# A two-layer decoder trunk: the routing's rank arithmetic partly moved to PSUM and ScalarE, one U product moved behind the rank sums

### Which function is being tuned?

```python
def peer_ffn(x, w_q, sub_keys, u, v):
    q = (x @ w_q).reshape(b, s, PEER_HEADS, 2, PEER_DQ // 2)          # 8 heads, 2 halves
    sc = jnp.einsum('bshcd,hcnd->bshcn', q, sub_keys)                 # 128 keys per half
    s1, i1 = lax.top_k(sc[..., 0, :], PEER_TOPK)                      # 16 of 128
    s2, i2 = lax.top_k(sc[..., 1, :], PEER_TOPK)
    cand = (s1[..., :, None] + s2[..., None, :]).reshape(...)
    cidx = (i1[..., :, None] * PEER_NKEYS + i2[..., None, :]).reshape(...)
    top_s, pos = lax.top_k(cand, PEER_TOPK)                           # 16 of the sums
    eidx = jnp.take_along_axis(cidx, pos, axis=-1)
    gate = jax.nn.softmax(top_s, axis=-1)
    ...                                                               # gelu(x . u[eidx]) * gate, summed over v[eidx]
```

### Which lines change?

The first halves' best values are copied to PSUM by ScalarE (`values_out`); the candidate sums read them there. The best 16 sums, their positions and three of the arrays of the rank arithmetic lie in PSUM banks 0 to 2. The casts of the indices move ahead of the candidate sums. The zero matmuls that open banks 0 to 3 move behind the wait for the rank one-hots. U product 9 moves behind the rank sums, product 10 between the gate blocks: nine, one, six, one. On VectorE, the low parts of slot 8 move between the two comparisons of L1694, those of slot 9 behind the gates, those of slot 10 between the gate blocks.

```diff
@@ -87,7 +87,7 @@
 NB = SEQ // TB
 LEAD = QP + 1
 EARLY = 8
-AFTER = {1: EARLY + 3, 4: EARLY + 4, 7: EARLY + 5, 10: EARLY + 6, 13: EARLY + 7}
+AFTER = {1: EARLY + 2, 3: EARLY + 3, 5: EARLY + 4, 8: EARLY + 5, 11: EARLY + 6, 13: EARLY + 7}
 assert NB == QP and max(AFTER.values()) == QP - 1
 
 
@@ -302,10 +302,13 @@
         v16 = ar(A_RT, T, HC, TOPK)
         i16 = ar(A_RT + 512, T, HC, TOPK).bitcast(U32)
         i16b = ar(A_RT + 1024, T * HC * TOPK // 2).bitcast(BF16).rearrange("p (c t r h) -> p c t r h", c=2, t=T, r=TOPK)
-        c16 = ar(A_RT + 1536, T, PH, TOPK)
-        p16 = ar(A_RT + 1792, T, PH, TOPK).bitcast(U32)
-        ab16 = ar(A_RT + 2048, 2, T * PH * TOPK).bitcast(U32)
-        step16 = ar(A_RT + 4000, 3, T * PH * TOPK).bitcast(U32)
+        gexp = ar(A_CAND, T, PH, TOPK)
+        n16 = T * PH * TOPK
+        va = bank(0, T, PH, TOPK)
+        p16 = bank(0, T, PH, TOPK, at=n16).bitcast(U32)
+        c16 = bank(1, T, PH, TOPK)
+        shift, low4, used_ = (v.bitcast(U32) for v in (bank(1, n16, at=n16), bank(2, n16), bank(2, n16, at=n16)))
+        first_, scaled = (ar(A_RT + 2048 + k * n16, n16).bitcast(U32) for k in range(2))
         ranks = ar(A_RT + 2560, T * PH * TOPK).bitcast(BF16).rearrange("p (c n) -> p c n", c=2)
         prod = ar(A_EQ, T * PH * TOPK * TOPK).bitcast(BF16).rearrange("p (c r n) -> p c r n", c=2, r=TOPK)
         rout = ar(A_RT + 3072, T, PH * TOPK)
@@ -341,6 +344,7 @@
         gelu_ok, w_ok, acc_ps = sem("gelu_ok"), sem("w_ok"), sem("acc_ps")
         sg_ok, ph_ok, pl_ok = sem("sg_ok"), sem("ph_ok"), sem("pl_ok")
         dve_step, act_step = sem("dve_step"), sem("act_step")
+        v_ok, va_ok = sem("v_ok"), sem("va_ok")
         part_ok, out_st, x_free = sem("part_ok"), sem("out_st"), sem("x_free")
 
         def split_ready(eng, L, n, i=0):
@@ -856,13 +860,13 @@
                 pe.wait_ge(sc_ok, 8 * L + 6)
                 hidden(0, 0, 4)
                 scores(3)
-                for p in range(1, EARLY + 2):
+                for p in range(1, EARLY + 1):
                     hidden(0, p)
 
+                pe.wait_ge(prod_ok, L + 1)
                 for b in range(4):
                     pe.matmul(bank(b, 512), zeros, finite, start=True, stop=False, skip_group_check=True)
 
-                pe.wait_ge(prod_ok, L + 1)
                 pe.wait_ge(sc_ok, 8 * L + 8)
                 for c in range(2):
                     for t in range(T):
@@ -873,7 +877,7 @@
                 for t in range(T):
                     ins = pe.transpose(bank(7, P, at=t * P), rout[:, t, :], ident)
                 ins.then_inc(rout_ps, 1)
-                hidden(0, EARLY + 2)
+                hidden(0, EARLY + 1)
                 pe.wait_ge(rout_dve, L + 1)
                 for n in range(NB):
                     spread(q0 + n, n % 2, n)
@@ -1202,11 +1206,24 @@
                         gelu(i, k, 4)
                         high(L, u_slot(0) + k + 2, i)
 
+                def values_out(g, n):
+
+                    for t in range(T):
+                        act.wait_ge(v_ok, 8 * L + 2 * (g + n - 1) + t + 1)
+                        act.activation(va[:, t, 2 * g:2 * (g + n), :],
+                                       v16[:, t, 4 * g:4 * (g + n), :].rearrange("p (h c) k -> p h c k", c=2)[:, :, 0, :],
+                                       ACT.Copy).then_inc(va_ok, 1)
+
                 scores_out(3)
-                lead(0, range(EARLY - 1))
+                values_out(0, 2)
+                lead(0, range(1))
+                values_out(2, 1)
+                lead(0, range(1, 2))
+                values_out(3, 1)
+                lead(0, range(2, EARLY - 1))
                 act.wait_ge(ge_in, L + 1)
-                act.activation(c16, c16, ACT.Exp).then_inc(ge_ok, 1)
-                lead(0, range(EARLY - 1, EARLY + 3))
+                act.activation(gexp, gexp, ACT.Exp).then_inc(ge_ok, 1)
+                lead(0, range(EARLY - 1, EARLY + 2))
                 act.wait_ge(rout_dve, L + 1)
                 for n in range(NB):
                     gates_out(0, 0, n)
@@ -1628,11 +1645,15 @@
                     for j in range(2):
                         low_half(dve, L, u_slot(p), 0, j, ulo_ok)
 
-                def best16(values, indices, scores):
+                def best16(values, indices, scores, done=None):
 
                     for o in (0, 8):
                         for v, _, s in zip(values, indices, scores):
-                            step(dve.max(v[:, o:o + 8], s))
+                            if o and done and v is values[-1]:
+                                dve.max(v[:, o:o + 8], s).then_inc(v_ok, 1)
+                                dve.wait_ge(v_ok, done)
+                            else:
+                                step(dve.max(v[:, o:o + 8], s))
                         settle()
                         for v, i, s in zip(values, indices, scores):
                             step(dve.max_index(i[:, o:o + 8], v[:, o:o + 8], s))
@@ -1646,9 +1667,14 @@
                     g, t = n // 2, n % 2
                     dve.wait_ge(sc_ok, 8 * L + n + 1)
                     m = range(4 * g, 4 * g + 4)
-                    best16([v16[:, t, j, :] for j in m], [i16[:, t, j, :] for j in m], [sc[:, t, j, :] for j in m])
-
-                first, second = (v16.rearrange("p t (h c) k -> p (t h) c k", c=2)[:, :, c, :] for c in range(2))
+                    best16([v16[:, t, j, :] for j in m], [i16[:, t, j, :] for j in m], [sc[:, t, j, :] for j in m], 8 * L + n + 1)
+
+                for c in range(2):
+                    step(dve.tensor_copy(i16b[:, c].rearrange("p t r h -> p t h r"),
+                                         i16.rearrange("p t (h c) k -> p t h c k", c=2)[:, :, :, c, :]))
+                first = va.rearrange("p t h k -> p (t h) k")
+                second = v16.rearrange("p t (h c) k -> p (t h) c k", c=2)[:, :, 1, :]
+                dve.wait_ge(va_ok, 6 * (L + 1))
                 flat = cand.rearrange("p t h n -> p (t h) n")
                 n_ = T * PH
                 for k in range(STAIR):
@@ -1657,43 +1683,39 @@
                     out_ = flat[:, :, k * TOPK:(k + 1) * TOPK].rearrange("p n (a b) -> p n a b", b=width)
                     step(dve.tensor_tensor(out_, last(a, width), mid(second[:, :, 0:width], 2, rows_), ALU.add))
                 settle()
+                dve.wait_ge(q_ok, N_Q * (L + 1))
                 for t in range(T):
                     m = range(PH)
                     best16([c16[:, t, j, :] for j in m], [p16[:, t, j, :] for j in m], [cand[:, t, j, :] for j in m])
 
                 step(dve.tensor_copy(gden[:, 0, :, :], c16[:, :, :, 0]))
-
                 pos_ = p16.rearrange("p t h k -> p (t h k)")
-                shift, scaled, used_ = (step16[:, k, :] for k in range(3))
                 step(dve.tensor_scalar(shift, pos_, 4, 7, ALU.logical_shift_right, ALU.bitwise_xor))
-                step(dve.tensor_scalar(scaled, pos_, 15, 16, ALU.bitwise_and, ALU.bitwise_or))
-                for c in range(2):
-                    step(dve.tensor_copy(i16b[:, c].rearrange("p t r h -> p t h r"),
-                                         i16.rearrange("p t (h c) k -> p t h c k", c=2)[:, :, :, c, :]))
-                settle()
-                dve.tensor_tensor(c16, c16, last(gden[:, 0, :, :], TOPK), ALU.subtract).then_inc(ge_in, 1)
-                low_lead(EARLY)
-                step(dve.tensor_scalar(scaled, scaled, 2, None, ALU.logical_shift_left))
-                settle()
-                step(dve.tensor_tensor(ab16[:, 0, :], scaled, shift, ALU.logical_shift_right))
-                settle()
-                step(dve.tensor_tensor(used_, ab16[:, 0, :], shift, ALU.logical_shift_left))
+                step(dve.tensor_scalar(low4, pos_, 15, 16, ALU.bitwise_and, ALU.bitwise_or))
+                settle()
+                dve.tensor_tensor(gexp, c16, last(gden[:, 0, :, :], TOPK), ALU.subtract).then_inc(ge_in, 1)
+                step(dve.tensor_scalar(scaled, low4, 2, None, ALU.logical_shift_left))
+                settle()
+                step(dve.tensor_tensor(first_, scaled, shift, ALU.logical_shift_right))
+                settle()
+                step(dve.tensor_tensor(used_, first_, shift, ALU.logical_shift_left))
                 settle()
                 step(dve.tensor_tensor(used_, scaled, used_, ALU.bitwise_xor))
                 settle()
-                step(dve.tensor_scalar(ab16[:, 1, :], used_, 2, 15, ALU.logical_shift_right, ALU.bitwise_and))
-                settle()
-                for c in range(2):
+                step(dve.tensor_scalar(low4, used_, 2, 15, ALU.logical_shift_right, ALU.bitwise_and))
+                settle()
+                for c, v in enumerate((first_, low4)):
                     step(dve.tensor_copy(ranks[:, c].rearrange("p (t k h) -> p t h k", t=T, k=TOPK),
-                                         ab16[:, c].rearrange("p (t h k) -> p t h k", t=T, h=PH)))
-                settle()
-
```

(12 more changed lines are left out.)

### What did one profiled run look like?

The page is one execution under the profiler, slowest core; times in us unless marked ns, Lnnn a source line. Parts: engine busy times, 40 slices in busy tenths (PEclk is TensorE's granted clock), DMA queues, the critical chain, the costliest instruction groups (busy, mean ns, idle before and its releaser), DMA issues.

```text
span 2088.5 us, 41430 instructions
## 1 busy us (share of the span) xinstructions
PE 2034.2 (97%) x15402; PEld 1790.8 (86%) x15410; DVE 1391.9 (67%) x2851; ACT 1003.2 (48%) x1517; POOL 817.9 (39%) x358
## 2 busy tenths in 40 slices
PE   7999998999999999999999999989999999999998
PEld 7989998888888888888898899888888888888887
DVE  6572898997667666444465639989877676655443
ACT  6664443334444444444566644433444444444444
POOL 5636720004434343434555367100043434344444
PEclk9999999999999999999999999999999999999999
DMA  7414442444555554555453144434444555555553
GB/s 263 147 38 166 162 162 102 161 161 181 181 181 182 181 181 181 182 193 188 164 195 127 42 162 162 142 106 159 161 182 180 182 181 182 180 185 195 181 192 111
DMA packets 49214, 342.66 MB, mean 164 GB/s; under 512 B 5840, under 2 KB 6992, under 8 KB 7888
## 3 DMA queue, kind: packets, MB, share of 16 engines
q1 hardware_dynamic: 48672, 337.94, 45.4%
q10 hardware_dynamic: 432, 3.21, 0.4%
HBM read 340.08 MB, written 1.05 MB: 163 GB/s over the span
## 4 chain that ended last, share of the span: by engine, by line
PE 85%; DVE 8%; ACT 3%; issue 2%; POOL 1%; DMA 0%; DVEq 0%; SPq 0%; ACTq 0%; POOLq 0%
PE psum L466 17%; PE psum L835 17%; PE psum L468 17%; PE psum L467 17%; PE psum L837 8%; DVE wl L377 2%; PE psum L809 1%; PE psum L800 1%; POOL wl L377 1%; PE psum L703 1%; ACT wh L365 1%; PE psum L770 1%; DVE arena L1741 1%; PE psum L569 1%; PE psum L567 1%
## 5 line engine op out<-in xcount | busy, mean ns | idle before, releaser
L377 POOL TENSOR_TENSOR wl<-ring,wh 128x1024 fp32r<-128x1024 f32 x336 | 795.7, 2389 | 1228.3 <-ACT wh L365 1228.3
L365 ACT ACTIVATE wh<-ring 128x1024 fp32r<-128x1024 f32 x628 | 643.6, 1047 | 321.3 <-PE psum L468 315.5
L835 PE MATMUL psum<-xx,wh 128*128 128x512 f32 x1504 | 534.1, 398 | 0.0
L837 PE MATMUL psum<-xx,wl 128*128 128x256 f32 x1504 | 418.5, 278 | 0.0
L466 PE MATMUL psum<-wh,Wh 128*128 128x512 f32 (+1 forms) x1056 | 412.8, 391 | 2.6 <-DVE Wl L1785 1.6
L468 PE MATMUL psum<-wh,Wl 128*128 128x512 f32 (+1 forms) x1056 | 408.3, 387 | 0.0
L467 PE MATMUL psum<-wl,Wh 128*128 128x512 f32 (+1 forms) x1056 | 407.7, 386 | 0.0
L377 DVE TENSOR_TENSOR wl<-ring,wh 128x1024 fp32r<-128x1024 f32 x292 | 343.9, 1219 | 61.4 <-ACT wh L365 61.3
L835 PEld LDWEIGHTS psum<-xx,wh 128*128 128x128 f32 x1504 | 282.4, 188 | 63.5
L837 PEld LDWEIGHTS psum<-xx,wl 128*128 128x128 f32 x1504 | 283.1, 188 | 1.1
L466 PE MATMUL psum<-xx,wh 128*128 128x256 f32 (+1 forms) x816 | 235.2, 288 | 3.0 <-DVE wl L377 2.1
(11 more groups left out here) (247 smaller groups left out, 2752.5 us busy)
## 6 DMA issues: line engine op xcount, KB each, us to landing
ring<-stream SPq DMA_DIRECT2D x318, 1024.0 KB, 4.8
arena<-keys ACTq DMA_DIRECT2D x2, 1024.0 KB, 6.5
smr<-rows SPq DMA_DIRECT2D x1, 1090.0 KB, 14.2
smr<-rows ACTq DMA_DIRECT2D x1, 1090.0 KB, 5.2
h<-x SPq DMA_DIRECT2D x2, 512.0 KB, 6.5
out<-h SPq DMA_DIRECT2D x4, 256.0 KB, 2.2
sm<-cols SPq DMA_DIRECT2D x1, 704.0 KB, 10.1
kst<-consts SPq DMA_DIRECT2D x1, 431.5 KB, 9.0
```

Source lines behind the costliest of these rows:

```text
L365: nc.scalar.activation(wh[:, buffer_of(L, n), c], ring[:, (L * SLOTS + n) % RING, c], ACT.Copy).then_inc(hi_ok, 1)
L377: eng.tensor_tensor(wl[:, b, c], ring[:, (L * SLOTS + n) % RING, c], wh[:, b, c].bitcast(F32), ALU.subtract).then_inc(done, 1)
L835: pe.matmul(bank(4 + e, 512), w[0][:, e, k, :], xx[:, k, :, :].rearrange("p a t -> p (a t)"), start=(k == 0), stop=False, skip_group_check ...
L837: ins = pe.matmul(bank(4 + e, SEQ), w[1][:, e, k, :], xh[:, k, :], start=False, stop=(k == DC - 1), skip_group_check=True)
```

### How fast was the old version?

| what | us |
|---|---|
| median of three runs | 2092.11 |
| profiled execution | 2090.3, span 2088.5 |
| TensorE busy | 2034.2 (97%) |
| VectorE busy | 1391.9 (67%) |
| 205 to 295 us (first layer's routing): TensorE, VectorE, GpSimd busy | 89.48, 81.66, 54.76 |
| 295 to 376 us (rank sums, gate blocks): TensorE, VectorE, GpSimd busy | 70.22, 71.95, 0.00 |
| from one GELU of a U product to the next (277.53 to 283.29) | 5.76 |
| L1736, the narrow one-hot of a gate block | 0.421 each |
| L1674, a 128x256 f32 subtraction on VectorE | 0.43 |
| 32 matmuls of one gate block (L800), with nothing to wait for | 0.97 |
| end of the last U product before the rank sums, and their first matmul | 294.6, 297.37 |

### Faster or slower?

The kernel needs nearly the same time, 0.28% less.

The kernel after takes 2085.93 us (median of 11 runs, 2081.93 to 2089.61), the kernel before 2091.77 us beside it (11 runs). The ratio is 0.9972, with a 95% interval of 0.9965 to 0.998: 5.8 us or 0.28% less. The profiled execution of after has a span of 2082.8 us, that of before 2088.5.

What follows compares the result with a forecast made beforehand. TensorE was taken to bound the stretch except where it waits for VectorE, 9.7 us a layer; 0.7 + 4 - 0.5, called about 4.5 us, made 9 us in two layers, hence 2083 us, range 2077 to 2090.

Steps and rivals of the forecast that it cites:

- the gate blocks: Between gate blocks: VectorE bounds groups of three (9.4 us against TensorE's 8.7); 8.0 us of waiting becomes some 4.
- the candidate sums and the shift: VectorE's routing: both held up by GpSimd; with PSUM, sums 6.31 to about 2 us, shift 2.50 to 0.3.
- The chain of VectorE would shorten by 9.4 us, less 1: Before rank one-hots: sums 4.3, shift 2.2, low parts 2.36, copy some 0.5; less perhaps 1 us for slower accesses.
- the shift and the copy: VectorE's chain before the rank one-hots: the shift gives 2.2 us, the copy some 0.5.
- slower accesses: VectorE's chain before the rank one-hots: perhaps 1 us of the shortening is lost.
- the wait for the rank one-hots would fall by 0.7 us: Ahead of the rank sums: one-hots come near 289, so TensorE's wait of 1.7 us falls to about 1.
- the arrival of TensorE: Ahead of the rank sums: without one U product (5.76 us) and zero matmuls, near 288.0 us instead of 294.6.
- ScalarE's copies of the best values to PSUM: In the routing: the copies delay two of ScalarE's roundings, costing TensorE perhaps 0.5 us.
- 0.7 + 4 - 0.5: Sum for a layer: one-hots wait, plus gate blocks, minus ScalarE's copies; given as about 4.5 us.
- The named way to the slow side: In the routing: GpSimd still holds sums and shift, chain shortens 2.4 us, one-hots wait 7; about 2095 us; slower 0.07.

### Why was the prediction right in sign and range, and too large in size?

The forecast was 2083 us with a range of 2077 to 2090; measured were 2085.9. Forecast were 9 us won, measured 5.8.

**Main cause of the outcome.** VectorE builds each gate block and TensorE multiplies it. TensorE's waits for VectorE between the first quarter's gate blocks fell from 8.0 to 4.0 us in the first layer and from 7.1 to 4.0 in the second. Only two blocks fit in the buffers, and the third of three in a row costs TensorE 1.57 us; with a sixth U product between the blocks two such groups are left of four, which is 3.1 us; in the first layer a wait of 0.85 us for the last block went too. Ahead of the rank sums (where TensorE needs VectorE's one-hots of the ranks) 0.9 us a layer was lost. All waits of this stretch together went from 11.3 to 8.2 us and from 11.0 to 8.2, 5.9 us in two layers, and 5.8 were measured.

Neither half of the change moved the median alone: with only the U products and low parts moved the ratio to the kernel before was 0.9999, with only the routing's arithmetic changed (and the low parts placed so that VectorE doesn't stand) 1.0003, with both 0.9972. By the waits each half did win something, 1.8 and 1.1 us a layer. With the order alone the wait in front stood in one piece of 3.9 us, and the U product behind it ran at a lower clock (8.3 and 7.5 us in the two layers instead of 5.8).

**Right in size, wrong in its reason: the gate blocks.** The prediction had VectorE as the limit in groups of three blocks, 9.4 us of work against TensorE's 8.7, and forecast that 8.0 us of waiting become some 4. They became 4.0, also with the order changed alone. But a block takes VectorE 2.15 us and not 2.4, so with its low parts (2.3) a group is 8.8 us of work for VectorE and, with its waits taken off, as much for TensorE, and VectorE itself stood 1.56 us in each group of the kernel before until TensorE had read a block (8.0 us in the stretch from 295 to 376 us). The buffers are the limit there, two deep, and not VectorE's rate: by the prediction's own rates a group of three would wait 0.7 us, and 1.57 were waited before and after. That the size came out is in part luck. A third buffer was not tried, so this reading rests on the timelines.

**Right: the candidate sums and the shift were held by GpSimd, and PSUM frees them.** Forecast were 6.31 to about 2 us and 2.50 to 0.3; measured 1.97 and 0.42. GpSimd's part is shown by what it does to the casts: with its instructions cut to 0.32 us each, the casts of the indices took 1.36 us instead of 3.84. The Trainium skill, page "SBUF — State Buffer", section "SBUF: two separate sides", states the rule: GpSimd and VectorE take turns at one pair of SBUF ports, for whole instructions, when VectorE has two SBUF inputs or runs in a two-port mode. The trace agrees: with one operand in PSUM the same sums ran in 1.75 us while GpSimd was busy (in the kernel with the casts of the indices moved behind the low parts, sums starting at 252.69 us).

**Wrong: the chain of VectorE would shorten by 9.4 us, less 1.** It shortened by 5.5. The prediction had listed the two casts of the indices nowhere, as they were only moved. But they were moved from a place where GpSimd had just ended (1.4 us) to one where it is busy (3.4), 2.0 us lost. That is the step that failed most. The small steps between the sums and the one-hots gave 1.3 us where 1.7 were forecast (2.7 for the shift and the copy, less 1 for slower accesses): a shift or mask of 256 elements that took 0.28 us takes 0.42 with its operand in PSUM, while the steps with two inputs kept 0.42, and a cast of ranks out of PSUM takes 1.57 us where one out of SBUF takes 0.76 with GpSimd's instructions short. The Trainium skill, page "VectorE: DVE Perf Modes", section "Why PSUM operands drop a tier", gives the reason: an operand in PSUM rules out the two-port mode. The rows of the shifts agree, 0.28 against 0.42. The search for the best 16 sums, 0.3 us longer, makes up most of the rest.

Nor would it have helped to place the casts better: with the two casts of the indices moved behind GpSimd's last instruction they took 1.38 us, but two other instructions grew by 2.0 us, and the waits stayed 8.2 us a layer. What VectorE gains before GpSimd is done, near 279 us, is mostly waited off again at the next instruction that needs the ports.

**Wrong: the wait for the rank one-hots would fall by 0.7 us.** It went from 1.7 to 1.9. Besides the chain, the arrival of TensorE was misjudged: it was taken to be 288.0 us, as the zero matmuls (0.8 us) were subtracted from a time (294.6) that was already the one ahead of them; it came at 289.9. With the right arrival the forecast chain would have given no wait at all; the two errors partly cancelled.

**Half right: 0.5 us lost to ScalarE's copies of the best values to PSUM.** The one wait in front went from 0.45 to 0.71 us, so the copies cost 0.3. But the U product ahead of the rank sums now waits 0.4 us for its low parts, which VectorE makes only behind the first comparison; the prediction didn't see that. Together about 0.7.

In the prediction's own terms, a layer: 0.7 + 4 - 0.5 forecast, which is 4.2 us and not the 4.5 that it went on with, so two layers are 8.4 and not 9; -0.2 + 4.0 - 0.7 measured, 3.1 us. The named way to the slow side, PSUM not freeing VectorE from GpSimd, did not occur. With the order alone, where the routing stayed slow, the forecast for that way was 7 us of waiting for the rank one-hots; there were 3.9 us for the low parts of slot 8, a U product that took up to 2.5 us longer behind them, and no wait for the one-hots, which were ready by then.

### What carries over to other kernels?

When two engines alternate over a double buffer, spread the filler work so that no group of the slow engine's items is longer than the buffers are deep; that halved the waits here without any engine doing less. Such a shift takes filler from another place, and pays in full only if the chain it used to cover gets shorter by as much: with the order changed alone the wait in front grew to 3.9 us in one piece, the clock fell behind it, and nothing was left of the gain. An engine that is waited for is not for that the slower one: look whether it stands waiting for a buffer itself, as VectorE did here. When VectorE's instructions are moved, list each with what GpSimd does at its new time, and with what its inputs' makers (here ScalarE's rounding) have done by then; an instruction "only moved" grew from 1.4 to 3.4 us here, and another stood 3.6 us.

### What did the runs show of the hardware that was not expected?

- VectorE's held instruction gets in between two GpSimd instructions that follow each other at once. With four low parts in a row GpSimd took 9.84 us in the kernel after and 9.49 with the casts away from there; the two casts at that place lasted 1.12 and 3.13 us, where they last 0.76 and 1.01 with GpSimd's instructions cut to 0.32 us. The searches for maxima and indices of VectorE kept 0.28 us each beside a busy GpSimd.
- TensorE's clock falls towards its lower level for a few us behind some waits. Behind the 3.9 us wait of the kernel with the order alone it did so in both layers (0.50 from 288 to 292 us, 0.75 from 1326 to 1330). In the kernel after, first layer, three of the U products between the gate blocks took 7.3, 7.3 and 6.9 us instead of 5.8; in the second layer none did. Two stretches of the kernel after, 4 us each, with the busy time of each engine and PEclk in the column behind GpSimd's:

```profile
328.00:332.00 4.00, 2.20 (x83) 2.05 (x79) 3.52 (x6) 3.33 (x6) 0.00 (x0) 1.00 0.76 262
332.00:336.00 4.00, 4.00 (x21) 4.00 (x22) 4.00 (x7) 0.40 (x1) 0.00 (x0) 0.58 0.02 4
```

TensorE was busy 2.20 of 4 us at full clock, and had a mean clock of 0.58 in the 4 us behind, between its levels of 1.2 and 2.4 GHz. The kernel before had the same 2.20 of 4 us from 328 to 332, and its clock stayed at 1.00. Which of the short waits is followed by such a fall differs from layer to layer, and between the runs of one kernel the time goes with the mean clock, by 1.4 to 2.3 us for each 0.001. The Trainium skill, page "TensorE: Matmul & The Clock Gate", section "HAM oscillation — how this bites in real kernels", describes such falls behind idle time. The trace agrees for the 3.9 us wait; the clock fell here behind waits of 1.57 us too, which are shorter than the idle times of the page's example. The matmuls of the U product stood 0.21 us apart instead of 0.12 in those stretches.
